# Three-pass products in attention's output projection, a one-pass causal bias, and earlier loads for the samples' step of the scan

## The chip, the cores and the metric

The kernel runs on one core of a Trainium2 chip. The metric is the device time of one execution in microseconds (us). TensorE (PE) multiplies, VectorE (DVE), ScalarE (ACT) and GpSimd (POOL) work element by element, and SyncE (SP) issues most of the DMAs. An execution under the profiler has a span, from its first to its last instruction, and a device time that is a little longer.

## The reference

One inference step of a two-layer decoder trunk for 1024 prompt tokens and 8 samples of 4 tokens, 1056 tokens in all, with a width of 1024. Cut to what the change touches:

```python
# layer 0: differential attention (4 heads, two maps each) and a convolution module side by side
s = einsum('bqhmd,bkhmd->bhmqk', qi, k) * scale
s = where(kpos[None, :] <= qpos[:, None], s, -inf)            # causal bias
pr = softmax(s); att = pr[:, :, 0] - lam * pr[:, :, 1]
o = einsum('bhqk,bkhe->bqhe', att, v)
o = rmsnorm(o, subln) * (1 - lam_init)                        # by head, 512 channels in all
c = silu(layernorm(conv(...) + conv_b))                       # 512 channels
h = h + concat([o, c]) @ w_out_ab                             # output projection, 1024 x 1024
h = h + swiglu(rmsnorm(h))
# layer 1: RWKV-7; for the prompt a scan in chunks of 64 tokens, for the samples one step of 4 tokens
S = S * d + sa * b + v * k ; y = S r                          # samples start from state_wkv
h = h + rwkv_out @ rwkv_wo ; h = h + swiglu(rmsnorm(h)) ; y = rmsnorm(h)
```

All arrays but the page table are 32-bit floats.

## The kernel before

Activations lie with channels on the 128 partitions and tokens along the free axis: `hT` holds 8 tiles of 1056 tokens, worked on in three chunks of 352 (`TC`). The program is a list of stages; each is a block with one hand-written instruction list per engine, ordered by semaphores, and no engine passes the end of a block before the others.

A product of two 32-bit operands stands in the program as one matmul and in the trace as two records. In the FFN, the combined input projection and the queries, keys and values the operands are split instead: ACT copies the operand to a rounded type (F32R, the tiles `..._hi`), another engine subtracts that from the operand (`..._lo`), and three matmuls per tile of the contraction (hi x hi, hi x lo, lo x hi) replace the one; each is one record.

Three stages matter here.

- `attention` (prefix `att`): 32 units of one head and 128 queries. For unit u+1 PE computes two maps of scores (L902), adds the causal bias to the diagonal block of each with a product of the identity and the constant `causal` (L905, 128x128, 32-bit), does a share of the samples' attention, transposes unit u's probabilities (L914), and multiplies them with the values (L925). DVE takes the maxima (L1033) and mixes the two maps (L1041 to L1047); ACT copies the transposes out (L1139), then computes the exponentials of the next unit (L1129).
- `finish_mix` (prefix `fw`): per chunk, DVE and ACT normalize the heads (`mixT`, in the trace `a_qT`) and the convolution (`convT`, in the trace `a_glu`), with sums by PE (L1222, L1230, L1237); then PE projects eight output tiles m (L1250: eight matmuls over k), DVE adds each to the residual (L1375), ACT squares it (L247) for the next norm. The normalization of chunk n+1 is spread over the eight units of chunk n: for instance logs and roots (L1294, L1301, two table loads) at m = 3 on ACT, the products with the roots at m = 4 on DVE, gates (L1306) at m = 5. SP loads all of `w_out`, eight tiles of 512 KB, then the residual `x`.
- `prompt_chunks` (prefix `ch`) and after it `sample_chunk` (prefix `sc`): the scan over 16 chunks, then the samples' step. SP loads the step's inputs (L2309) and eight state tiles (L2311) at the head of `sample_chunk`; PE begins with four groups of small products of these inputs and one of masked results (L2328 to L2346), then multiplies the states (L2354, 128 matmuls), while POOL decays the states (L2321).

## Time and profile before

| | us |
|---|---|
| median of 3 runs (3480.76 to 3488.69) | 3485.49 |
| the profiled execution | 3489.72 |
| its span | 3488.0 |
| `attention`, from PE's first scores on | 301.7 to 522 |
| `finish_mix`, until the projection starts | 522 to 542 |
| `finish_mix`, projection | 542 to 675 |
| end of the scan's matmuls | 2393.2 |
| `sample_chunk` | 2394 to 2452 |

The device time is 1.7 us above the span. The chain that the page prints holds nothing but the last norm, so what bounds the kernel is read from the stages: where PE runs without a gap, its own pace; where it waits, the last wait.

### The profile page before, as it was taken

The numbers are of one execution on the slowest core, as the hardware profiler recorded it, in microseconds if no ns is written. First come the engines' busy times: TensorE is split into PE (matmuls) and PEld (weight loads), VectorE is DVE, ScalarE is ACT, GpSimd is POOL, SyncE is SP. The second block draws the span as 40 slices with busy tenths as digits, with TensorE's granted clock in tenths as the row PEclk, the third lists the DMA queues.
The fourth block names the chain that finished last, engine by engine and source line by source line (L and its number), as shares of the span: only waits on it lengthen the run. The fifth ranks groups of instructions, "written<-read, shape, count | busy, mean of one in ns | idle before, by whom it ended". The sixth has DMA issues, their size and how long they took to land. (4 is left out here: it accounts for less than half of the span.)

```text
span 3488.0 us, 65674 instructions
## 1 busy us (share of the span) xinstructions
PE 3270.0 (94%) x28910; PEld 2815.5 (81%) x28910; DVE 1215.9 (35%) x2093; ACT 886.7 (25%) x1633; POOL 540.9 (16%) x435
## 2 busy tenths in 40 slices
PE   8997888899999999799999799998888999999997
PEld 6995455599999999764666699997355999999996
DVE  5885542321111211524454444442333311112114
ACT  4122434321111111201545223221322311111112
POOL 1342110012222222100010111111000112222121
PEclk9999999999999999899999899997698999999998
DMA  2234532011111111021233422221300111111112
GB/s 103 64 77 134 156 111 98 25 43 43 49 43 46 52 37 50 30 81 51 95 123 121 100 49 49 49 49 37 130 0 25 41 39 55 37 52 52 34 52 68
DMA packets 176270, 222.40 MB, mean 64 GB/s; under 512 B 104915, under 2 KB 126164, under 8 KB 175476
## 3 DMA queue, kind: packets, MB, share of 16 engines
q1 hardware_dynamic: 163556, 174.42, 17.2%
q0 software_dynamic: 12432, 43.80, 3.4%
q8 instruction: 229, 3.75, 0.4%
q14 instruction: 53, 0.43, 0.0%
HBM read 180.63 MB, written 37.55 MB: 63 GB/s over the span
## 5 line engine op out<-in xcount | busy, mean ns | idle before, releaser
L2794 PE MATMUL f_out<-f_u_hi,f_weights_hi 128*128 128x352 f32 x2112 | 687.1, 325 | 26.0 <-POOL f_weights_lo L2769 25.2
L2795 PE MATMUL f_out<-f_u_lo,f_weights_hi 128*128 128x352 f32 x2112 | 680.1, 322 | 0.0
L2796 PE MATMUL f_out<-f_u_hi,f_weights_lo 128*128 128x352 f32 x2112 | 679.5, 322 | 0.0
L2769 POOL TENSOR_TENSOR f_weights_lo<-f_weights,f_weights_hi 128x1024 fp32r<-128x1024 f32 (+2 forms) x168 | 323.1, 1924 | 1660.2 <-ACT f_weights_hi L2816 1660.2
L1609 PE MATMUL rf_out<-rf_mixed,rf_weights 128*128 128x352 f32 (+2 forms) x1344 | 411.5, 464 | 17.4 <-DVE rf_mixed L1785 17.4
L2794 PEld LDWEIGHTS f_out<-f_u_hi,f_weights_hi 128*128 128x128 f32 x2112 | 398.4, 189 | 31.9 <-POOL f_weights_lo L2769 26.9
L2795 PEld LDWEIGHTS f_out<-f_u_lo,f_weights_hi 128*128 128x128 f32 x2112 | 399.3, 189 | 0.0
L2796 PEld LDWEIGHTS f_out<-f_u_hi,f_weights_lo 128*128 128x128 f32 x2112 | 398.3, 189 | 0.0
L1609 PEld LDWEIGHTS rf_out<-rf_mixed,rf_weights 128*128 128x128 f32 (+2 forms) x1344 | 245.7, 185 | 178.2 <-issue 48.1
L2877 DVE TENSOR_TENSOR f_product<-f_out,f_gate 128x352 f32<-128x352 f32 x132 | 69.1, 525 | 860.4 <-PE f_out L2796 857.7
L2794 PE MATMUL f_out<-f_inner_hi,f_weights_hi 128*128 128x352 f32 x1056 | 342.2, 324 | 4.0 <-DVE f_inner_lo L2888 4.0
L2795 PE MATMUL f_out<-f_inner_lo,f_weights_hi 128*128 128x352 f32 x1056 | 340.1, 322 | 0.0
L2796 PE MATMUL f_out<-f_inner_hi,f_weights_lo 128*128 128x352 f32 x1056 | 339.7, 322 | 0.0
L2816 ACT ACTIVATE f_weights_hi<-f_weights 128x1024 fp32r<-128x1024 f32 (+2 forms) x168 | 146.2, 870 | 404.5 <-PE f_out L2796 400.6
L2881 DVE TENSOR_TENSOR all_hT<-f_out,all_hT 128x352 f32<-128x352 f32 x240 | 125.7, 524 | 326.8 <-PE f_out L2796 326.5
L2794 PEld LDWEIGHTS f_out<-f_inner_hi,f_weights_hi 128*128 128x128 f32 x1056 | 199.3, 189 | 4.5 <-issue 4.5
L2795 PEld LDWEIGHTS f_out<-f_inner_lo,f_weights_hi 128*128 128x128 f32 x1056 | 199.5, 189 | 0.0
L2796 PEld LDWEIGHTS f_out<-f_inner_hi,f_weights_lo 128*128 128x128 f32 x1056 | 199.1, 189 | 0.0
L2837 ACT ACTIVATE f_inner_hi<-f_product 128x352 fp32r<-128x352 f32 x132 | 65.6, 499 | 410.1 <-DVE f_product L2877 410.1
L2831 ACT ACTIVATE f_gate<-f_out 128x352 f32<-128x352 f32 x132 | 60.9, 465 | 366.7 <-PE f_out L2796 366.7
L287 DVE SCALAR_TENSOR_TENSOR conv_acc<-a_glu,all_vectors,conv_acc 128x1024 f32<-128x1024 f32 x116 | 149.3, 1287 | 3.4 <-PEq L319 0.3
L2551 PE MATMUL hw_out<-c_yT,hw_weights 128*128 128x352 f32 x384 | 119.9, 470 | 9.0 <-DVE all_hT L2634 9.0
(374 smaller groups left out, 4746.1 us busy)
## 6 DMA issues: line engine op xcount, KB each, us to landing
f_weights<-in_w_gu SPq DMA_DIRECT2D x88, 512.0 KB, 3.5
f_weights<-in_w_down SPq DMA_DIRECT2D x48, 256.0 KB, 2.6
rf_weights<-in_w_rkv SPq DMA_DIRECT2D x24, 512.0 KB, 4.2
f_weights<-in_w_down SPq DMA_DIRECT2D x32, 320.0 KB, 2.9
all_hT<-in_cache_k SPq DMA_DIRECT2D x32, 256.0 KB, 4.9
all_hT<-in_cache_k POOLq DMA_DIRECT2D x32, 256.0 KB, 4.2
all_hT<-in_cache_v SPq DMA_DIRECT2D x32, 256.0 KB, 4.1
all_hT<-in_cache_v POOLq DMA_DIRECT2D x32, 256.0 KB, 4.2
```

Of the source, the lines that this page charges most:

```text
L287: dve.scalar_tensor_tensor(dst, src, w, acc[:], ALU.mult, ALU.add).then_inc(tap, 1)
L1609: mm = pe.matmul(out[rows, :TC], w[:, k], x[:, k, chunk(n)], start=(k == 0), stop=(k == KD - 1))
L2551: mm = pe.matmul(out[w % 2][:, :TC], w_o[:, m, k * P:(k + 1) * P], yT[:, k, cols], start=(k == 0), stop=(k == KD - 1))
L2769: pool.tensor_tensor(lo[:, s, :w], raw[:, s, :w], hi[:, s, :w].bitcast(F32), ALU.subtract).then_inc(lo_ready, 1)
L2794: pe.matmul(out, hi[:, s, w], x_hi, start=(k == 0), stop=False)
L2795: pe.matmul(out, hi[:, s, w], x_lo, start=False, stop=False)
L2796: last = pe.matmul(out, lo[:, s, w], x_hi, start=False, stop=(k == parts - 1))
L2816: act.activation(hi[:, s, :w], raw[:, s, :w], ACT.Copy).then_inc(hi_ready, 1)
L2831: act.activation(gate[:, n], banks[0][n][:, :TC], ACT.Silu).then_inc(evacuated[0], 1)
L2837: act.activation(fh[:, t % FF_RING, chunk(n)], prod[:, n], ACT.Copy).then_inc(f_hi, 1)
L2877: dve.tensor_tensor(prod[:, n], banks[1][n][:, :TC], gate[:, n], ALU.mult).then_inc(evacuated[1], 1)
L2881: dve.tensor_tensor(out, banks[s][n][:, :TC], out, ALU.add).then_inc(evacuated[s], 1)
```

## The change

1. In `finish_mix` the weights are loaded tile by tile into two slots (`raw`), split by ACT (`weights_hi`) and POOL into whole hi and lo copies (16 tiles of 512 KB in SBUF that stay for all three chunks), and the eight parts of a chunk are split by ACT (`parts_hi`) and DVE (`parts_lo`) into a ring of 12 tiles. The projection's eight matmuls become 24 in F32R. SP loads tiles 0 and 1, then `x`, then each further tile as soon as POOL is done with its slot.
2. In `attention` the identity and the causal constant are copied to F32R tiles by ACT at the head of the stage, and the bias is a product of these.
3. The samples' inputs and states get rooms in a stage around both `prompt_chunks` and `sample_chunk`; the states use input slots of the scan's chunks 13 and 14, and SP issues all loads in `prompt_chunks`, behind the last chunk's inputs.

```diff
@@ attention
+        one_r, causal_r = st.sb("one_rounded", [P, P], F32R), st.sb("causal_rounded", [P, P], F32R)
+                    if u == 0:
+                        pe.wait_ge(mask_ready, 2)
                     for m in range(2):
-                        pe.matmul(S[m][:, i * P:nk], K.ident, K.causal, start=False, stop=True).then_inc(scored[m], 1)
+                        pe.matmul(S[m][:, i * P:nk], one_r[:], causal_r[:], start=False, stop=True).then_inc(scored[m], 1)
+                act.activation(one_r[:], K.ident, ACT.Copy).then_inc(mask_ready, 1)
+                act.activation(causal_r[:], K.causal, ACT.Copy).then_inc(mask_ready, 1)
                 exps(0)
@@ finish_mix, SP
                 for m in range(KD):
-                    sp.dma_start(w_out[:, m], A["w_out"][m]).then_inc(weights_in, 16)
-                sp.dma_start(hT[:], A["x"]).then_inc(reloaded, 16)
+                    if m >= 2:
+                        sp.wait_ge(w_lo, m - 1)
+                    sp.dma_start(raw[:, m % 2], A["w_out"][m]).then_inc(weights_in[m % 2], 16)
+                    if m == 1:
+                        sp.dma_start(hT[:], A["x"]).then_inc(reloaded, 16)
@@ finish_mix, POOL
+                for m in range(KD):
+                    pool.wait_ge(w_hi, m + 1)
+                    pool.tensor_tensor(wl[:, m], raw[:, m % 2], wh[:, m].bitcast(F32), ALU.subtract).then_inc(w_lo, 1)
@@ finish_mix, PE, project(w)
-                    if w == 0:
-                        pe.wait_ge(weights_in, 16 * KD)
-                    if m == 0:
-                        pe.wait_ge(head_normed, AH * (n + 1))
-                        pe.wait_ge(gated, BT * (n + 1))
+                    if n == 0:
+                        pe.wait_ge(w_lo, m + 1)
                     if w >= 2:
                         pe.wait_ge(added, w - 1)
                     for k in range(KD):
-                        mm = pe.matmul(out[w % 2][:, :TC], w_out[:, m, k * P:(k + 1) * P], part(k)[:, chunk(n)],
-                                       start=(k == 0), stop=(k == KD - 1))
+                        q = n * KD + k
+                        if m == 0:
+                            pe.wait_ge(part_lo, q + 1)
+                        at, c = q % PART_RING, slice(k * P, (k + 1) * P)
+                        pe.matmul(out[w % 2][:, :TC], wh[:, m, c], xh[:, at], start=(k == 0), stop=False)
+                        pe.matmul(out[w % 2][:, :TC], wh[:, m, c], xl[:, at], start=False, stop=False)
+                        mm = pe.matmul(out[w % 2][:, :TC], wl[:, m, c], xh[:, at], start=False, stop=(k == KD - 1))
+                        if m == KD - 1 and k < KD - 1:
+                            mm.then_inc(part_free, 1)
@@ finish_mix, ACT
+                def weights_hi(m):
+                    act.wait_ge(weights_in[m % 2], 16 * (m // 2 + 1))
+                    act.activation(wh[:, m], raw[:, m % 2], ACT.Copy).then_inc(w_hi, 1)
+                def parts_hi(n, ks):   # waits for head_normed or gated, and for part_free
+                        act.activation(xh[:, q % PART_RING], part(k)[:, chunk(n)], ACT.Copy).then_inc(part_hi, 1)
                 for w in range(NCH * KD):
                     n, m = divmod(w, KD)
+                    if n == 0 and m + 2 < KD:
+                        weights_hi(m + 2)
...
+                        if m == 6:
+                            parts_hi(n + 1, range(AHEAD))
+                        if m == 7:
+                            parts_hi(n + 1, range(AHEAD, KD))
                     act.wait_ge(added, w + 1)
@@ finish_mix, DVE: parts_lo(0) before the loop, parts_lo(n + 1) at m = 6 (four) and m = 7 (four), ahead of the unit's add
+                        dve.wait_ge(part_hi, q + 1)
+                        dve.tensor_tensor(xl[:, q % PART_RING], part(k)[:, chunk(n)], xh[:, q % PART_RING].bitcast(F32),
+                                          ALU.subtract).then_inc(part_lo, 1)
@@ prompt_chunks, SP (and the same loads taken out of sample_chunk)
+                ahead.load_inputs(sp, scratch)
+                for c in (NC - 3, NC - 2):
+                    for B in groups:
+                        sp.wait_ge(B.out_products, out_product(c, "Y"))
+                    ahead.load_states(sp, A, c)
                 for B in groups:
                     sp.wait_ge(B.s_ready, NC)
```

ACT's list at the head of `finish_mix`, up to the second chunk's first squares (`fw_stat` are the logs and roots, `a_glu` at L1306 and L1340 the gates). Before:

```order
L1279 ACTIVATE fw_squares<-a_qT 128x352 x4
L1286 ACTIVATE fw_squares<-a_glu 128x352 x4
L1294 ACT_TABLE_LOAD
L1294 ACTIVATE fw_stat<-fw_heads,all_constants 128x352 x4
L1296 ACTIVATE fw_stat<-fw_var,all_constants 128x352
L1301 ACT_TABLE_LOAD
L1301 ACTIVATE fw_stat<-fw_stat 128x352 x5
L1306 ACT_TABLE_LOAD
L1306 ACTIVATE a_glu<-a_glu,all_vectors 128x352 x4
L1279 ACTIVATE fw_squares<-a_qT 128x352 x4
```

The same list, now:

```order
L1313 ACTIVATE fw_squares<-a_qT 128x352 x4
L1345 ACTIVATE fw_weights_hi<-fw_weights 128x1024
L1320 ACTIVATE fw_squares<-a_glu 128x352 x4
L1345 ACTIVATE fw_weights_hi<-fw_weights 128x1024
L1328 ACT_TABLE_LOAD
...
L1340 ACTIVATE a_glu<-a_glu,all_vectors 128x352 x4
L1355 ACTIVATE fw_parts_hi<-a_qT 128x352 x4
L1355 ACTIVATE fw_parts_hi<-a_glu 128x352 x4
L1345 ACTIVATE fw_weights_hi<-fw_weights 128x1024
L1313 ACTIVATE fw_squares<-a_qT 128x352 x4
```

Two weight copies stand ahead of the first logs, and eight part copies and a third weight copy between the gates and the next squares.

SP's list from the scan's last chunk on, before:

```order
L1971 DMA ch_v_in<-scratch_v 128x8x64
L1974 DMA out_wkv_p<-ch_S 128x256 x2
L1961 UNCONDITIONAL_BRANCH
L2306 UNCONDITIONAL_BRANCH
L2309 DMA sc_b<-scratch_b 128x8x32
L2309 DMA sc_ar<-scratch_a 128x8x32
L2309 DMA sc_ar<-scratch_r 128x8x32
L2309 DMA sc_k<-scratch_k 128x8x32
L2309 DMA sc_v<-scratch_v 128x8x32
L2311 DMA sc_states<-in_state_wkv 128x512 x8
```

The same list, now (the branches are the end of the scan's block and the start of the samples'; rows that repeat are left out):

```order
L2066 DMA c_v_in<-scratch_v 128x8x64
L2036 DMA c_b<-scratch_b 128x8x32
...
L2036 DMA c_v<-scratch_v 128x8x32
L2040 DMA c_b_in<-in_state_wkv 128x512
...
L2040 DMA c_v_in<-in_state_wkv 128x512
L2074 DMA out_wkv_p<-ch_S 128x256 x2
L2056 UNCONDITIONAL_BRANCH
L2406 UNCONDITIONAL_BRANCH
L2410 DMA out_wkv_s<-sc_states_new 128x512 x8
```

The 13 loads moved over the end of the block and ahead of the stores of the prompt's last state.

## Rows read from the trace of the kernel before

**Rows 1.** The page, part 1: busy time of each engine, share, instructions

```profile
PE 3270.0 (94%) x28910; PEld 2815.5 (81%) x28910; DVE 1215.9 (35%) x2093; ACT 886.7 (25%) x1633; POOL 540.9 (16%) x435
```

**Rows 2.** Stretches: length; busy PE, PEld, DVE, ACT, POOL (records); clock; DMA; GB/s

```profile
301.50:522.00 220.50, 183.65 (x1188) 108.29 (x1188) 110.00 (x262) 79.72 (x198) 36.34 (x59) 0.93 0.44 138
542.00:675.00 133.00, 131.68 (x438) 83.67 (x438) 35.48 (x77) 40.98 (x76) 0.00 (x0) 0.99 0.02 9
1000.00:1100.00 100.00, 100.00 (x631) 100.00 (x630) 17.82 (x35) 15.31 (x23) 22.96 (x12) 1.00 0.18 53
2393.30:2400.00 6.70, 0.00 (x0) 0.00 (x0) 0.00 (x0) 0.35 (x1) 0.00 (x0) 0.65 0.73 125
2400.00:2408.00 8.00, 3.87 (x162) 3.57 (x164) 4.89 (x13) 0.66 (x2) 0.06 (x1) 0.50 0.71 244
2455.00:2530.00 75.00, 64.37 (x122) 28.12 (x121) 22.81 (x43) 27.27 (x47) 0.00 (x0) 0.62 0.30 115
```

**Rows 3.** Timeline of PE in the projection: start, length, instruction

```profile
579.20 2.53 PE L1250 MATMUL fw_out<-a_qT,fw_weights 128*128 128x352 f32 x8
...
583.93 2.53 PE L1250 MATMUL fw_out<-a_qT,fw_weights 128*128 128x352 f32 x8
```

**Rows 4.** Groups by form: out<-in, shape, count; busy, mean ns; idle before

```profile
L2769 POOL TENSOR_TENSOR f_weights_lo<-f_weights,f_weights_hi 128x1024 fp32r<-128x1024 f32 x88 | 211.0, 2398 | 1180.4 <-ACT f_weights_hi L2816 1180.4
...
L2816 ACT ACTIVATE f_weights_hi<-f_weights 128x1024 fp32r<-128x1024 f32 x88 | 92.5, 1051 | 92.9 <-PE f_out L2796 89.1 <-DMA f_weights<-in_w_gu 3.9
...
L2837 ACT ACTIVATE f_inner_hi<-f_product 128x352 fp32r<-128x352 f32 x132 | 65.6, 499 | 410.1 <-DVE f_product L2877 410.1
...
L2888 DVE TENSOR_TENSOR f_inner_lo<-f_product,f_inner_hi 128x352 fp32r<-128x352 f32 x132 | 61.3, 520 | 0.0
```

**Rows 5.** Timeline of ACT ahead of the projection: table load for the logs; first gates

```profile
531.19 1.28 ACT L1294 ACT_TABLE_LOAD   x1
...
539.48 2.39 ACT L1306 ACTIVATE a_glu<-a_glu,all_vectors 128x352 f32<-128x352 f32 x4
```

**Rows 6.** Timeline of PE: the projection's first unit

```profile
542.02 4.21 PE L1250 MATMUL fw_out<-a_qT,fw_weights 128*128 128x352 f32 x8 [8.16 <-ACT a_glu L1306]
546.06 2.53 PE L1250 MATMUL fw_out<-a_glu,fw_weights 128*128 128x352 f32 x8
```

**Rows 7.** DMA issues: count, KB each, median us from issue to landing

```profile
f_weights<-in_w_gu SPq DMA_DIRECT2D x88, 512.0 KB, 3.5
...
all_hT<-in_x SPq DMA_DIRECT2D x1, 4224.0 KB, 19.7
```

**Rows 8.** Timeline of PE in attention: bias, samples' selection, values

```profile
425.21 0.71 PE L905 MATMUL att_scores<-all_constants 128*128 128x128 f32 x4
425.76 0.96 PE L988 MATMUL att_sample_bank<-all_constants,att_sample_out 128*128 128x16 f32 x8
...
427.98 1.80 PE L925 MATMUL att_out<-att_attT,a_values 128*128 128x128 f32 x14 [0.45 <-ACT att_attT L1139]
```

**Rows 9.** Waits in attention (310 to 522): total, times, longest

```profile
DVE att_nmax L1033 <- PE att_scores L905: 24.8, 14, 3.4
...
PEld att_turned L914 <- DVE att_prob L1047: 5.7, 7, 1.0
```

**Rows 10.** Timeline of PE in the samples' step, with idle before and its end

```profile
2400.08 1.08 PE L2328 MATMUL sc_b_ar<-sc_ar,sc_b 64*32 64x64 f32 x32 [6.85 <-DMA sc_v<-scratch_v]
...
2407.92 13.82 PE L2354 MATMUL sc_s_ar<-sc_ar,sc_states 64*64 64x8 f32 x256 [4.05 <-DMA sc_states<-in_state_wkv]
```

**Rows 11.** Timeline of SP: its first DMA in the samples' step

```profile
2394.14 0.38 SPq L2309 DMA_DIRECT2D sc_b<-scratch_b  x1
```

**Rows 12.** Timeline of POOL and DVE in the scan: DVE beside POOL, and alone

```profile
2335.45 1.24 POOL L1990 TENSOR_TENSOR ch_k_end<-ch_k_in,c_chunk_decay 128x512 f32<-128x512 f32 x1
...
2334.68 2.29 DVE L2220 TENSOR_TENSOR ch_XT<-ch_DT,all_constants 128x256 f32<-128x256 f32 x2
...
2361.83 0.75 DVE L2220 TENSOR_TENSOR ch_XT<-ch_DT,all_constants 128x256 f32<-128x256 f32 x2
```

More of the change, by code:

```diff
@@ L1179, in _ @@
                             sample_out(HB + (p - 51) // 3)
+PART_RING = 12
 def finish_mix(nc, mixT, convT, K, vec, hT, rstd, A):
     with Stage(nc, "fw") as st:
-        w_out = st.sb("weights", [P, KD, KD * P])
+        raw = st.sb("weights", [P, 2, KD * P])
+        wh, wl = st.sb("weights_hi", [P, KD, KD * P], F32R), st.sb("weights_lo", [P, KD, KD * P], F32R)
+        xh, xl = st.sb("parts_hi", [P, PART_RING, TC], F32R), st.sb("parts_lo", [P, PART_RING, TC], F32R)
         sq = st.sb("squares", [P, 2 * BT, TC])
@@ L1199, in finish_mix @@
         projected, added = st.sem("projected"), st.sem("added")
-        reloaded, weights_in = st.sem("residual_reloaded"), st.sem("weights_loaded")
+        reloaded, weights_in = st.sem("residual_reloaded"), [st.sem(f"weights_loaded{s}") for s in range(2)]
+        w_hi, w_lo = st.sem("weights_hi_ready"), st.sem("weights_lo_ready")
+        part_hi, part_lo, part_free = st.sem("part_hi_ready"), st.sem("part_lo_ready"), st.sem("part_free")
+        AHEAD = PART_RING - KD
         sub = vec[:, VEC.at["subln"]]
@@ L1362, in _ @@
                 normalize(0)
+                parts_lo(0, range(KD))
                 dve.wait_ge(reloaded, 16)
@@ L1372, in _ @@
                             normalize(n + 1)
+                        if m == 6:
+                            parts_lo(n + 1, range(AHEAD))
+                        if m == 7:
+                            parts_lo(n + 1, range(AHEAD, KD))
                     dve.wait_ge(projected, w + 1)
@@ L2277, in sample_chunk @@
         updates = (PA, KA, VB, KT)
-        ins, states = st.sem("inputs_loaded"), st.sem("states_loaded")
+        ins, states = ahead.loaded, ahead.states_loaded
         ends, decayed = st.sem("ends_ready"), st.sem("states_decayed")
@@ L2307, in _ @@
             def _(sp):
-                for n, dst in (("b", b_in[:]), ("a", ar[:, :, 0]), ("r", ar[:, :, 1]), ("k", k_in[:]), ("v", v_in[:])):
-                    sp.dma_start(dst, scratch[n][:, :, TP:].rearrange("q p t -> p q t")).then_inc(ins, 16)
-                for q in range(PAIRS):
-                    sp.dma_start(S[:, q], A["state_wkv"][q]).then_inc(states, 16)
                 for q in range(PAIRS):
@@ L2659, in rwkv_layer @@
             yT = s2.sb("yT", [P, KD, T])
-            prompt_chunks(nc, el, yT, K, cst, scratch, O)
-            sample_chunk(nc, el, yT, K, cst, A, scratch, O)
+            with Stage(nc, "c3") as s3:
+                ahead = SampleInputs(s3)
+                prompt_chunks(nc, el, yT, ahead, K, cst, A, scratch, O)
+                sample_chunk(nc, el, yT, ahead, K, cst, O)
             finish_heads(nc, yT, hT, rstd, lora, lora_g2, bonus_stored, K, vec, A, scratch)
```

60 lines of the change are left out of this document (51 added, 9 removed).

## The prediction

> **What bounds the kernel now.** The page's first part shows PE busy for 94% of the span and no other engine over 35% [rows 1]. That average is not enough, so I read the three stages of the change one by one. In the projection PE is busy for 131.68 of 133.00 us at a granted clock of 0.99 [rows 2]: PE alone sets this stage, and what one unit costs there counts in full. In attention PE is busy for 183.65 of 220.50 us [rows 2]: PE is the largest share, but there are gaps, in which a faster product can vanish. In the samples' step PE waits 6.85 us for the inputs and, after four microseconds of work, 4.05 us for the states [rows 10], with nothing else in flight: these are bare DMA waits.
>
> **The projection's passes.** A unit is eight products over k. Two units' first halves start at 579.20 and 583.93 [rows 3], so a unit takes 4.73 us, 0.296 per record with 16 records. The three-pass form of the same shapes, operands and order already runs in the FFN: 631 records in 100.00 us of unbroken PE time [rows 2], 0.1585 each. A unit has 24 of them, 3.80 us. Saved: 0.93 x 24 units = 22.2 us, all on the path.
>
> **What the split adds there.** Weights: eight ACT copies at 1.05 us and eight POOL subtractions at 2.40 [rows 4]; parts: 24 ACT copies at 0.50 and 24 DVE subtractions at 0.52 [rows 4], 13 us on either engine. In the projection ACT is busy for 40.98 and DVE for 35.48 of 133 us [rows 2], so there is room in sum; what counts is the order.
>
> At the head: the first weight copy falls into ACT's wait for the centred convolution. The second stands between the squares and the logs, and the logs began at 531.19 with no gap before them [rows 5]: the chain to the gates moves by 1.05 us. The gates ended at 541.87 (539.48 + 2.39 [rows 5]), and PE began at 542.02 [rows 6]. Now a part copy (0.50) and a part subtraction (0.52) stand between, then the parts follow each other by at most half a microsecond. Start later by 1.05 + 0.50 + 0.52 = 2.1 us. PE's first eight records take 4.04 us, to 546.06 [rows 6], where eight take 2.37 in a full run: 1.7 us go to the clock. That stays, and with two microseconds more idle time before it could double: 0 to 1.7 us more.
>
> In the first chunk: tile m+2 is copied by ACT at the head of unit m's list, behind the square of unit m-1. It may use its slot once POOL is done with tile m; it then needs 3.5 us to land [rows 7], 1.05 and 2.40. Two slots give (3.5 + 1.05 + 2.4)/2 = 3.5 us per tile against 3.80 per unit, and the first three units have the next chunk's sums (2.37 us each) behind them besides. Tiles 2 and 3 are queued behind `x`, which took 19.7 us from issue to landing with eight tiles ahead of it [rows 7]; with two tiles ahead, at the same rate (5.2 MB instead of 8.3), it lands near 537 and tiles 2 and 3 by 540, before ACT asks for them at 546. The tightest place is tile 6: ACT copies it behind the logs and roots of chunk 1 (two table loads and ten logs and roots; at the head from 531.19 to the gates' table load near 538.2, 7.0 us [rows 5]). Written out from these durations, POOL has it ready 0.6 us before PE wants it. The parts of the next chunk, at m = 6 and 7, hold DVE's add back by some 3 us; PE asks for that add a unit later, with 0.8 us to spare. So the cover is thin in two places; I charge 1.5 us for both and for the clock, with ends at 0 and 6 us.
>
> **A lock between DVE and POOL.** In the scan two DVE additions that read two SBUF tiles take 2.29 us while POOL multiplies (its second instruction runs from 2335.45 for 1.24 us, and both engines end together, at 2336.7 and 2337.0) and 0.75 us alone [rows 12]: 0.77 us lost by each. The Trainium skill (SBUF — State Buffer, Who interferes with whom) says more: a DVE instruction with two SBUF inputs and a GpSimd instruction that reads SBUF exclude each other, and the second is blocked for the whole of the first. By that rule a 2.40 us subtraction would hold back a DVE product by up to its own length. The two agree in direction; the row measures only POOL instructions of about 1.2 us, and the price below for the longer ones is a rival.
>
> **The causal bias.** Four records (two products) take 0.55 us before the next instruction, from 425.21 to 425.76 [rows 8]. The trace has no rounded product of 128 columns. Below: a 32-bit record of 128 columns costs (1.80 - 0.28)/13 = 0.117 us in the values' product [rows 8], and if a rounded pass is half of one, as about holds at 352 columns (0.1585 to 0.296), it costs 0.058, so 0.12 for the pair. Above: as much as a pass of 352 columns, 0.1585, so 0.32 for the pair; and no saving at all if another wait ends last. I take 0.27 for the pair, a little above the 32-bit record's pace, which is the nearest row: 0.28 us saved per unit. The Trainium skill (TensorE: Matmul & The Clock Gate, Back-to-back issue gap) gives 81 ns for a product of 128 columns in a stream; by that, an estimate, the pair is 0.16 and the saving 0.39, and the sum would be 2.3 us lower. How much is on the path: DVE sat waiting for the bias in 14 of 32 units, and PE waited for the mixed probabilities in 7 [rows 9]; those 7 lose the gain, in the rest the transposes and the exponentials behind them move up. I count two thirds: 32 x 0.28 x 2/3 = 6 us, with ends at 0 and 32 x (0.55 - 0.12) = 14. The two copies at the head (about 0.3 us each, an estimate from ACT's 0.50 for 352 columns) lie beside PE's first scores, 0.7 us; without that cover, 0.6 us once.
>
> **The samples' loads.** SP's first DMA of the stage was issued at 2394.14 [rows 11], so that is when the block opens; PE began at 2400.08 [rows 10]. With the inputs there, PE begins at about 2394.4: 5.7 us. The second wait, 4.05 us, goes whole, if the last three state tiles have landed: they are issued when chunk 14's outputs are done, with chunk 15's solve, state and outputs still to come. The loads stand in SP's queue behind the last chunk's inputs and ahead of the stores of the prompt's state, which wait for chunk 15 anyway. Late next is DVE: its two products for the chunk's ends read two SBUF tiles, and POOL's eight decays (about 1.1 us each, by the same shape in [rows 12]) now start with them; one lost decay each moves the mask of the first result by up to 2 us, of which PE has 1 to spare: +1, with ends 0 and 5 (POOL holding on for five of its eight). The clock fell during the idle stretch (0.65 on average over 6.7 us, so about two microseconds after the scan's end) and stood at 0.50 for the products that followed [rows 2]. If the idle stretch is one microsecond long, these products, 3.87 us of PE [rows 2], run at the higher level: -1.9. Ends: 0, and -8.8 if the states' product (13.82 us [rows 10]) also ran at 2.4 GHz, for which nothing speaks, since 13.8 us of it without a gap did not raise the clock. Sum of this part: -5.7 - 4.05 + 1 - 1.9 = -10.7.
>
> **Sum.** -22.2 + 2.1 + 1.5 - 6 - 10.7 = -35.3 us on 3489.72, the profiled execution (span 3488.0): 3454.4. That execution lies 4.2 us above the median of the runs, 3485.49; against the median: **3450**.
>
> **Rivals.**
> *The bias gives nothing and the clock in the samples' step stays low.* For it: attention's gaps, and a granted clock of 0.93 there [rows 2], which less work on the array may lower. Against: DVE's 24.8 us of waiting for exactly this product. 3450 + 6 + 1.9 = 3458. Chance 0.17.
> *POOL blocks DVE in the first chunk, by the lock's rule.* Each of the six subtractions inside the projection holds back an add by its 2.40 us, and PE a unit later: 6 x 2.4 = 14 us, and the samples' products wait for POOL to the bound above, +4: 3450 + 18 = 3468. Against: PE has two banks, so an add has a unit of slack. Chance 0.12. [...]
> *The products save more:* the bias near 14 us and the states' product partly at the higher clock: 3450 - 8 - 4 = 3438. Chance 0.13.
> *The clock stays at 1.2 GHz in the projection, and the kernel is slower.* If PE waits shortly in each unit for a part, a weight tile or an add, the clock may stay at the lower level, as in the output projection of the second layer, where PE, busy for 64.37 of 75 us, was granted 0.62 [rows 2]. A pass at half the clock takes somewhat less than twice 0.1585, say 0.30, a unit 7.2 us, and 24 x 3.4 = +82 us: 3532. It decides from the point where 35/82, 43% of the projection, runs at the lower level. Against: the stage's waits are one or two in 24 units by the schedule above. Chance 0.04.
> *The split doesn't do what it says*, because PE waits for weight tiles through all of chunk 0 (say 8 us a unit, the serial path of land, copy and subtract with ACT's other work): 8 x 3.5 = 28 us back, 3478. Chance 0.03.
>
> **How the numbers follow.** The forecast has 0.51, its own range 3442 to 3457. The cases from 3438 to 3468 hold 0.93, and the unknown costs reach about as far (all good ends together 3433, all bad 3467), so the range is 3434 to 3468. About 0.2%, 7 us, is what a measurement of this kernel can tell from no change. Faster by more: all cases but the slow clock, and a part of the serial one: 0.94; within: 0.02; slower: 0.04.
>
> **What would show it.** Right: projection records 0.159 us apart and units of 3.80; no wait of PE for weights_lo or parts_lo beyond the first unit; PE's first projection record 2 us later after the stage's start than before; bias pairs near 0.27 us; attention some 214 us long; no DMA wait in the samples' step, PE starting within half a microsecond of the block. Wrong: a granted clock clearly under 0.97 in the projection; rows in which PE waits for POOL or for an add in units 2 to 8; an attention stage of the old length; DVE's products in the samples' step ending with POOL's eighth decay.

## The result

The changed kernel takes 3449.39 us (median of 4 runs, 3448.62 to 3450.16), the kernel before 3484.24 (4 runs, 3480.76 to 3488.69): a ratio of 0.9896 with a 95% interval of 0.9881 to 0.9911, or 34.85 us by the medians. The forecast was 3450.

The profiled executions differ by more, by 41.1 us (spans 3488.0 and 3446.9): that of before lies 5.5 us above its median. So the stages of these two traces alone don't say what each part is worth, and the experiments' traces are needed beside them.

The first part of the page of after answers to [rows 1]: PE has 37 us less to do, DVE, ACT and POOL have some 20 us more each.

```profile
PE 3233.1 (94%) x29038; PEld 2824.9 (82%) x29038; DVE 1235.3 (36%) x2117; ACT 904.9 (26%) x1667; POOL 562.8 (16%) x443
```

Stretches of after, columns as in [rows 2]: the projection's first 17 passes; the rest of it; the samples' first products; the product of their states.

```profile
532.89:538.00 5.11, 5.11 (x17) 5.11 (x18) 5.11 (x9) 4.50 (x11) 2.08 (x1) 0.50 0.00 0
538.00:644.60 106.60, 105.38 (x611) 98.97 (x611) 42.73 (x89) 48.24 (x90) 12.58 (x6) 1.00 0.07 21
2367.00:2370.90 3.90, 2.43 (x162) 2.14 (x162) 3.90 (x7) 0.38 (x1) 3.90 (x4) 1.00 0.02 4
2370.90:2384.50 13.60, 13.60 (x259) 13.58 (x257) 6.45 (x7) 0.28 (x1) 5.90 (x5) 0.51 0.01 4
```

The second row is the projection as forecast: PE busy for 105.38 of 106.60 us at a granted clock of 1.00 (2.4 GHz). The first row is five microseconds at 0.50 (1.2 GHz) behind PE's wait at the head. The last row is the states' product at 0.51, as long as before [rows 10].

In the timeline of PE in after (start, length, instruction) a pass takes 0.16 us, as in the FFN, where [rows 3] had two records of 0.296. Behind a sum with 32-bit operands the first pass seems to take 0.43, from 547.64 to 548.07; there are seven such places in the stage. It is no added cost: this pass starts 0.03 us behind the sum's last record (its eight records take from 545.55 to 547.64, 2.09 us, where eight at 0.296 make 2.37). The sum and the first pass together take 2.52 us, and their two prices add up to 2.53.

```profile
538.88 0.32 PE L1282 MATMUL fw_out<-fw_parts_lo,fw_weights_hi 128*128 128x352 f32 x1
539.04 0.32 PE L1283 MATMUL fw_out<-fw_parts_hi,fw_weights_lo 128*128 128x352 f32 x1
539.23 2.63 PE L1252 MATMUL fw_mean<-a_glu,all_constants 128*128 128x352 f32 x8
...
545.55 2.53 PE L1260 MATMUL fw_heads<-fw_squares,all_constants 128*128 128x352 f32 x8
547.64 0.59 PE L1281 MATMUL fw_out<-fw_parts_hi,fw_weights_hi 128*128 128x352 f32 x1
548.07 0.32 PE L1282 MATMUL fw_out<-fw_parts_lo,fw_weights_hi 128*128 128x352 f32 x1
...
565.47 0.32 PE L1283 MATMUL fw_out<-fw_parts_hi,fw_weights_lo 128*128 128x352 f32 x1
565.98 0.40 PE L1281 MATMUL fw_out<-fw_parts_hi,fw_weights_hi 128*128 128x352 f32 x1 [0.19 <-DVE all_hT L1444]
566.21 0.32 PE L1282 MATMUL fw_out<-fw_parts_lo,fw_weights_hi 128*128 128x352 f32 x1
```

The last three rows are one of PE's short waits in this stage. Its idle time is 0.19 us, but the two passes take 0.74 us from 565.47 to 566.21 instead of 0.32: the wait costs 0.42.

Read from the timelines, the lengths of the stages in the profiled execution of every kernel that follows (us). Attention: from PE's first scores to the next stage's first squares. Head: on to the projection's first pass. Projection: on to the FFN's first product. Samples: from the end of the scan's last product to the first product of the output stage. Front: on to that stage's first output product, in code that no kernel here changes.

| kernel | attention | head | projection | samples | front |
|---|---|---|---|---|---|
| before | 221.29 | 19.04 | 143.98 | 58.53 | 68.07 |
| after | 210.25 | 21.67 | 125.70 | 48.33 | 64.49 |
| bias alone | 209.15 | 19.76 | 144.13 | 58.19 | 64.58 |
| passes alone | 218.34 | 20.94 | 125.05 | 58.62 | 65.11 |
| loads alone | 216.97 | 19.04 | 143.82 | 46.91 | 64.44 |
| after, no bias | 201.17 | 20.94 | 125.55 | 48.58 | 65.18 |
| after, decays late | 213.23 | 21.67 | 125.48 | 48.31 | 64.46 |
| after, PE kept busy | 210.05 | 21.67 | 125.25 | 47.60 | 68.65 |
| after, head in another order | 214.87 | 18.08 | 128.83 | 48.42 | 65.12 |
| after, states first | 213.03 | 21.65 | 125.46 | 49.21 | 66.29 |
| after, additions early | 209.37 | 21.67 | 124.26 | 48.45 | 68.66 |
| after, PE busy, additions early | 214.00 | 21.65 | 121.31 | 47.21 | 65.18 |
| the same and the copy early | 209.35 | 20.73 | 121.64 | 47.13 | 64.58 |

Each cell is one execution, and the columns show how much a stage moves without any change to it. Attention with the 32-bit bias is 217.0 to 221.3, with the rounded one 209.2 to 214.9. The front is 64.4 to 66.3 or 68.1 to 68.7, with the old code and with the new. Its windows in before and in after, 13 us behind the stage's first product (columns as above), show what differs:

```profile
2464.70:2471.20 6.50, 4.65 (x9) 1.90 (x8) 2.13 (x4) 1.92 (x4) 0.00 (x0) 0.67 1.03 418
```

```profile
2427.20:2433.70 6.50, 3.50 (x10) 1.27 (x8) 3.65 (x7) 2.85 (x6) 0.00 (x0) 1.00 1.03 420
```

The clock stood at 1.00 one such window longer in after, and DVE and ACT got on with more in it. In the other traces the length goes with the clock of the same window: 0.67 to 0.71 in the three long fronts, 0.85 in the one of 66.29 us, 1.00 in the rest. Two of the long ones have the whole change in them. So the 3.6 us that the front is shorter in the trace of after are no gain of the change.

### The profile page after: what moved, and what is told of

Read it like the earlier page. It is cut to its first block and busy times, and to the rows that moved or that the text cites. A ratio compares the mean times of both kernels' runs of the same rounds, so it can differ in the third digit from the quotient of the medians.

```text
span 3446.9 us, 66014 instructions
## 1 busy us (share of the span) xinstructions
PE 3233.1 (94%) x29038; PEld 2824.9 (82%) x29038; DVE 1235.3 (36%) x2117; ACT 904.9 (26%) x1667; POOL 562.8 (16%) x443
## 3 DMA queue, kind: packets, MB, share of 16 engines
q8 instruction: 230, 3.77, 0.5%
## 5 line engine op out<-in xcount | busy, mean ns | idle before, releaser
L1678 PE MATMUL rf_out<-rf_mixed,rf_weights 128*128 128x352 f32 (+2 forms) x1344 | 411.4, 464 | 17.4 <-DVE rf_mixed L1854 17.4
```

Source lines behind the costliest of these rows:

```text
L1678: mm = pe.matmul(out[rows, :TC], w[:, k], x[:, k, chunk(n)], start=(k == 0), stop=(k == KD - 1))
```

## The experiments

**The three parts, each alone.** Each kernel is the one before with one part of the diff (the parts as listed in the section on the change):

```
attention:        pe.matmul(S[m][:, i * P:nk], one_r[:], causal_r[:], start=False, stop=True)
finish_mix:       wh x xh, wh x xl, wl x xh   in place of   w_out x part
prompt_chunks:    ahead.load_inputs(sp, scratch) ... ahead.load_states(sp, A, c)
```

> The kernel before with the causal bias alone changed (two rounded copies and the product of them). Theory A, the prediction's: 0.28 us less of PE in each of 32 units, two thirds of it on the path, -6 us; attention from its first scores to the next stage's first squares 221.3 -> 215, device time 3478. Theory B, from the traces of before and after (221.29 and 210.25 us): the whole product is on the path, 32 x 0.26 = 8.3, and the other 2.7 us of that difference are time at the lower clock, which falls differently from run to run; 213 us in the stage, device time 3476. Theory C: the 11 us of the two traces are all the bias; 210 us in the stage in this run too, device time 3473.

Measured: 3476.09 us (median of 12 runs) beside 3483.22 for the kernel before in 17 runs, ratio 0.9978 (0.9969 to 0.9987), so -7.7 us (-10.8 to -4.5). The time is that of theory B; the stage of 209.15 us is that of theory C, but by the table one execution of this stage can't tell them apart.

> The kernel before with the output projection alone changed (weights and parts split, 24 rounded passes a unit). Theory A, the prediction's sum for this stage: -22.2 + 2.1 + 1.5 = -18.6, device time 3465.6. Theory B, from the two traces: the stage from its first squares to the next stage's first product goes from 163.02 to 147.37, -15.7, because the first pass behind each sum's 32-bit product costs 0.43 instead of 0.16 (6 times) and the first products run longer at the lower clock; device time 3468.5. In both, the projection begins 2 to 2.6 us later after the stage's start.

Measured: 3462.91 us, ratio 0.9943 (0.9929 to 0.9957), so -19.9 us (-24.7 to -15.0). The stage, head and projection together, is 145.99 us, 17.0 less, between the two theories. The reason that theory B gives for the first passes doesn't hold (see the rows above).

> The kernel before with the samples' loads alone moved into the scan. Theory A, the prediction's: -10.7, device time 3473.5. Theory B, by the two traces: from the scan's last product to the output stage's first product 58.6 -> 48.3, -10.2, and nothing behind it; device time 3474. Theory C: the 3.6 us by which the front of the output stage was shorter in the trace of after (68.0 -> 64.5) come with this change; device time 3470.5 and 64.5 us there. By B that front is 68 or 64.5 whichever way the clock fell in the profiled run.

Measured: 3472.00 us, ratio 0.9963 (0.9950 to 0.9976), so -12.9 us (-17.4 to -8.4); 11.6 us in the stage. The front is 64.44 us here, but 64.58 and 65.11 also where the loads were not moved: theory C falls.

Each part does in its own stage what it does in the whole, within the spread of the columns. The three gains sum to 40.5 us where the whole gains 34.9, but each has an interval of 3 to 5 us to both sides, and the means of the stages add up to 34.6 (next section). There is no sign that one part spoils another, though a loss of a few microseconds would not show.

**How much of the bias product is on the path.** The changed kernel without it:

```diff
...
-                        pe.matmul(S[m][:, i * P:nk], one_r[:], causal_r[:], start=False, stop=True).then_inc(scored[m], 1)
...
+                            if c + w == nk:
+                                mm.then_inc(scored[m], 1)
```

> The changed kernel with the causal bias left out altogether (the scores signal themselves; later tokens are not masked, and that part of the computation is missing). It measures how much of the bias product is on the path: its pair took 0.28 to 0.37 us before the next product in the trace of after, some 0.30. If the whole product is on the path, 32 x 0.30 = 9.6 us less, device time 3440. If two thirds are, 6.4 less, 3443. If other waits end last once the product is short (DVE's maxima, ACT's exponentials), within 2 us of 3449.

Measured: 3439.14 us (3436.11 to 3442.83), 10.3 less than after, and attention 201.17. Against the mean of the nine executions with the rounded bias, 211.5, that is 10.3 us less too; against the shortest and the longest of them it is 8.0 and 13.7. Of after's 32 pairs, all but the first, behind which PE waits, give a price: a pair takes 0.37 us before the next product in 22 of 31 places, and 0.28 at best, in four; here one of each:

```profile
420.41 0.44 PE L909 MATMUL att_scores<-att_causal_rounded,att_one_rounded 128*128 128x128 f32 x2
420.69 1.01 PE L992 MATMUL att_sample_bank<-all_constants,att_sample_out 128*128 128x16 f32 x8
...
427.18 0.44 PE L909 MATMUL att_scores<-att_causal_rounded,att_one_rounded 128*128 128x128 f32 x2
427.55 0.64 PE L980 MATMUL att_sample_bank<-all_hT,att_sample_attT 128*32 128x512 f32 x4
```

32 x 0.37 = 11.8, of which 10.3 are gone from the stage. So most of the product is on the path: nearly all of it by the means, though by the spread of the executions 8 us, two thirds of it, are not excluded. Two rows of the waits in attention fit that, of after and of the kernel without the bias (total, times, longest):

```profile
DVE att_nmax L1037 <- PE att_scores L909: 22.8, 14, 3.3
PEld att_turned L918 <- DVE att_prob L1051: 8.9, 10, 1.3
```

```profile
DVE att_nmax L1035 <- PE att_scores L904: 17.2, 13, 2.8
PEld att_turned L916 <- DVE att_prob L1049: 14.7, 13, 1.7
```

As the product shrinks, DVE's wait for the scores goes from 24.8 [rows 9] to 22.8 and 17.2 us, and PE's wait for DVE's probabilities from 5.7 to 8.9 and 14.7. The second does grow as the prediction feared, but slower than the product shrinks.

**What the first unit of the projection waits for.** In the trace of after POOL's subtraction of a weight tile falls on DVE's additions of the convolution's bias for the next chunk (the first row is the same four additions at the head of the stage, with POOL idle):

```profile
511.31 1.33 DVE L1395 TENSOR_SCALAR a_glu<-a_glu,all_vectors 128x352 f32<-128x352 f32 x4
...
535.72 3.46 DVE L1395 TENSOR_SCALAR a_glu<-a_glu,all_vectors 128x352 f32<-128x352 f32 x4
...
535.92 2.44 POOL L1243 TENSOR_TENSOR fw_weights_lo<-fw_weights,fw_weights_hi 128x1024 fp32r<-128x1024 f32 x1 [12.40 <-ACT fw_weights_hi L1345]
```

The additions take 2.13 us more beside POOL's 2.44. The Trainium skill (SBUF — State Buffer, Who interferes with whom) says that DVE instructions like these (tensor_scalar) can run in a mode with two ports, that in this mode they contend with GpSimd, and that whichever comes second is blocked for the whole of the first; the trace agrees to 0.3 us, 2.13 against 2.44. Yet PE, which needs these additions for its next sum, came to it just as they ended (539.23 in the timeline above, no idle time ahead of the row). Three runs show what covered them.

PE kept busy in its wait at the head, with products whose result is not used:

```diff
                 variances(0)
+                for _ in range(38):
+                    pe.matmul(mean[:, :P], K.ones, K.ident, start=True, stop=True)
```

> The changed kernel with 38 further products (constants, 128 columns, 32-bit, result not used) put on PE between the last sum of the first chunk and the projection, where PE waits some 10 us in the trace of after; by the 0.117 us of a record of 128 columns they take 76 x 0.117 = 8.9 us. Theory A: the 5.1 us of passes 0.293 apart at the projection's head are the cost of the wait alone; with PE busy ahead of it the passes are 0.16 apart from the first on, 2.3 us less, device time 3447. Theory B: the slow passes have another cause (weights or parts that come late), and nothing changes. Theory C: the products overrun the wait and the projection starts later, up to 3 us slower.

Measured: 3447.70 us (3445.80 to 3452.53); the projection 125.25. The clock did what theory A says, but the gain is not there. PE and the engines beside it in this run:

```profile
533.87 0.40 PE L1281 MATMUL fw_out<-fw_parts_hi,fw_weights_hi 128*128 128x352 f32 x1 [1.57 <-DVE fw_parts_lo L1422]
534.10 0.32 PE L1282 MATMUL fw_out<-fw_parts_lo,fw_weights_hi 128*128 128x352 f32 x1
...
536.69 3.45 DVE L1397 TENSOR_SCALAR a_glu<-a_glu,all_vectors 128x352 f32<-128x352 f32 x4
...
540.20 2.63 PE L1252 MATMUL fw_mean<-a_glu,all_constants 128*128 128x352 f32 x8 [2.23 <-DVE a_glu L1397]
```

The passes are 0.16 apart from the start, where the first row of after's stretches had 17 in 5.11 us. The first unit is done 4.1 us after its start instead of 6.3, and then PE waits 2.23 us for the additions that POOL holds up: the sum begins 6.33 us after the projection's start, as in after (6.34).

Those additions moved to the head of the stage, where DVE waits for the first mean, without the unused products and with them:

```diff
-                shift(0)
+                for n in range(NCH):
+                    shift(n)
                 centre(0)
...
-                        if m == 0:
-                            shift(n + 1)
```

> The changed kernel with DVE's additions of the convolution's bias for chunks 1 and 2 moved to the head of the stage, and nothing else. Theory A: the slow first passes and the slow additions hide each other; with the first unit as slow as before PE waits for the additions 0.8 us in the trace of after, and that is all there is to gain: 125.5 -> 124.7 us from the projection's first pass to the next stage's first product, device time 3449. Theory B: DVE, held by POOL, costs PE more than its waits show (adds that come late in the units behind): 2 us or more, device time 3447.

Measured: 3446.34 us (3439.58 to 3447.27); the projection 124.26, 1.2 us less than the mean of 125.45 in the five kernels that leave this stage as it is in after. The wait of 0.8 us that the expectation names is that for the third chunk's additions, which stood behind part subtractions in DVE's list; the blocked ones of the second chunk cost PE nothing here.

> The changed kernel with the 38 unused products on PE ahead of the projection and, besides, DVE's additions of the convolution's bias for chunks 1 and 2 moved to the head of the stage, where DVE waits 5.2 us for the first mean. With the unused products alone the first unit's passes were 0.16 apart, but PE then waited 2.23 us for these additions, which took 3.45 us beside POOL's subtraction where the first chunk's took 1.33 alone. Theory A: the slow additions are what took the gain; without them PE goes from the first unit into the means without a wait, and the projection up to the next stage's first product takes 123.2 instead of 125.5 us, device time 3447. Theory B: another wait ends last in the next unit (weight tiles, which POOL gives 2.4 us after ACT's copy), and 125.3 us remain.

Measured: 3445.72 us (3442.82 to 3448.22); the projection 121.31, 4.1 us less. One edit gives 0.2, the other 1.2, both together 4.1: the slow clock and the blocked additions hid each other. Of the 4.1, 2.4 are the faster first unit (3.90 us to the sum behind it instead of 6.34) and 1.2 what the early additions give alone. The other 0.5 lie behind the projection's last product, mostly in PE's wait for the first weights of the FFN. No edit touches that wait, and that stretch is 13.6 to 14.1 us long in the kernels with this stage as in after and 13.45 here.

ACT's second weight copy, in addition, behind the first and ahead of the convolution's squares (with 34 unused products instead of 38):

```diff
                 weights_hi(0)
+                weights_hi(1)
                 conv_squares(0)
-                weights_hi(1)
```

> As the run with the unused products (34 of them) and the early additions, and ACT's second weight copy directly behind the first, ahead of the convolution's squares, where ACT waits 1.4 us in the trace of after. Theory A: the copy's 1.05 us stands on the path to the projection's start as the prediction had it; the projection begins 20.6 us after the stage's first squares instead of 21.67, with 123.2 us to the next stage's first product, device time 3446. Theory B: the second tile lands too late for that place and holds the convolution's squares back by as much: 21.6 us again.

Measured: **3442.50 us** (3440.33 to 3443.48), ratio to before 0.9885 (0.9868 to 0.9902). The four runs of after are all above 3448, but its ratio to before, 0.9896 (0.9881 to 0.9911), overlaps with this one, and kernels that save nothing in these stages had medians from 3446.11 to 3452.53: the times alone don't show a gain over after. The stages do. The head is 20.73 instead of 21.67, as theory A has it, with the first mean as slow as in after. ACT's timeline there shows the copies in its waits, with the squares still waiting for DVE:

```profile
512.71 1.06 ACT L1347 ACTIVATE fw_weights_hi<-fw_weights 128x1024 fp32r<-128x1024 f32 x1 [1.42 <-DMA fw_weights<-in_w_out]
513.99 1.06 ACT L1347 ACTIVATE fw_weights_hi<-fw_weights 128x1024 fp32r<-128x1024 f32 x1 [0.23 <-DMA fw_weights<-in_w_out]
516.77 1.36 ACT L1322 ACTIVATE fw_squares<-a_glu 128x352 f32<-128x352 f32 x3 [1.72 <-DVE a_glu L1403]
```

By head and projection this version saves 5.0 us against the trace of after; the rest of the 6.9 between the medians can't be told from the stages' own spread.

Another order of ACT's list at the head, without the early additions:

```diff
                 weights_hi(0)
+                weights_hi(1)
                 conv_squares(0)
-                weights_hi(1)
                 logs(0)
                 roots(0)
-                gates(0)
-                parts_hi(0, range(KD))
+                parts_hi(0, range(AH))
+                for c in range(BT):
+                    gates(0, (c,))
+                    parts_hi(0, (AH + c,))
```

> The changed kernel with ACT's list at the head of the stage in another order: the second weight copy directly behind the first, ahead of the convolution's squares, where ACT waits 1.4 us in the trace of after; the heads' part copies ahead of the gates; each gate followed by its own part copy. Theory A, the prediction's chain (weight copy 1.05, gates, part copy 0.50, part subtraction 0.52 in a row ahead of PE): the copy's 1.05 us goes, and PE begins as soon as the first head is split, 2.9 us before it does in after (18.8 instead of 21.7 us after the stage's first squares), with the convolution's parts ready when PE comes to them: device time 3446.5. Theory B: PE begins earlier but waits for the convolution's parts, which come a table load and a gate later, and nothing or 1 us is left.

Measured: 3450.83 us (3446.90 to 3460.53). The projection begins 3.6 us earlier (18.08), of which 0.7 are the first mean at a higher clock and not the edit, and takes 3.4 us longer than the mean of 125.45: theory B. PE's waits in its first unit and behind it:

```profile
534.72 0.63 PE L1281 MATMUL fw_out<-fw_parts_hi,fw_weights_hi 128*128 128x352 f32 x1 [7.20 <-DVE fw_parts_lo L1422]
...
540.01 0.43 PE L1281 MATMUL fw_out<-fw_parts_hi,fw_weights_hi 128*128 128x352 f32 x1 [0.17 <-DVE fw_parts_lo L1422]
...
541.11 0.43 PE L1281 MATMUL fw_out<-fw_parts_hi,fw_weights_hi 128*128 128x352 f32 x1 [0.36 <-DVE fw_parts_lo L1422]
...
544.45 0.86 PE L1252 MATMUL fw_mean<-a_glu,all_constants 128*128 128x352 f32 x2 [2.60 <-DVE a_glu L1397]
```

Half a microsecond goes to the convolution's parts, which ACT can't deliver sooner in either order, and 2.60 to the same additions. A first instruction that starts earlier is worth nothing while the last of its inputs comes at the same time.

**What holds the samples' step.** In the trace of after DVE's two products for the chunk's ends run beside POOL's decays, and PE waits for the mask behind them; then it stops once more, for "issue":

```profile
2366.95 1.04 POOL L2417 TENSOR_TENSOR sc_states_decayed<-c_b_in,c_chunk_decay 128x512 f32<-128x512 f32 x1 [19.07 <-POOLq L2056]
2366.97 0.65 PE L2424 MATMUL sc_b_ar<-c_ar,c_b 64*32 64x64 f32 x32 [1.04 <-PEq L2056]
2366.97 1.31 DVE L2546 TENSOR_TENSOR sc_b_end<-c_b,c_chunk_decay 128x256 f32<-128x256 f32 x1 [3.37 <-PEq L2056]
...
2370.00 0.45 PE L2442 MATMUL sc_d_x<-sc_D,sc_DT 32*32 32x32 f32 x30 [1.18 <-DVE sc_DT L2538]
...
2370.74 0.22 PE L2442 MATMUL sc_d_x<-sc_D,sc_DT 32*32 32x32 f32 x2 [0.29 <-issue]
```

PE starts with the block and finds its inputs there (PEq L2056 in the rows is PE's branch at the end of the scan's block); a group of 32 records takes 0.65 us instead of 1.08 [rows 10], at a clock of 1.00 instead of 0.50. Two runs go after the waits. POOL held back until DVE has the ends:

```diff
                 pool.wait_ge(states, 16 * PAIRS)
+                pool.wait_ge(ends, 2)
```

> The changed kernel with POOL's eight decays of the samples' states held back until DVE has made its two products for the chunk's ends. In the trace of after these two took 1.31 and 1.26 us beside POOL's decays, where they took 0.43 and 0.42 in the trace of before with POOL idle, and PE then waited 1.18 us for DVE's mask. Theory A, the prediction's lock: without the overlap the two products take 0.43 us again, PE's wait goes, the samples' stage is 1.2 us shorter (47.3 -> 46.1 from its first product to the output stage's first), device time 3448. Theory B: DVE's later products are held back by POOL just as much, and PE waits as long: no change. Theory C: without the wait PE's clock doesn't fall to 1.2 GHz behind it, and the states' product (13.6 us at 0.50) takes about half: 8 us less, device time 3441.

Measured: 3452.53 us (3449.04 to 3452.84), the samples' stage 48.31 against 48.33. DVE is not held back any more, and something else takes its place:

```profile
2371.05 0.42 DVE L2547 TENSOR_TENSOR sc_b_end<-c_b,c_chunk_decay 128x256 f32<-128x256 f32 x1 [3.15 <-PEq L2056]
...
2372.83 0.45 PE L2443 MATMUL sc_d_x<-sc_D,sc_DT 32*32 32x32 f32 x30
...
2375.02 0.22 PE L2443 MATMUL sc_d_x<-sc_D,sc_DT 32*32 32x32 f32 x2 [1.74 <-issue]
```

DVE's two products take 0.42 us each, PE doesn't wait for the mask any more, and stops two records before the group's end for 1.74 us, in which the profile shows nothing that it waits for. None of the three theories had that.

The product of the states ahead of the masked one:

```diff
-                (the product of D and DT, 32 records)
                 for q in range(PAIRS):       # S[q] x ar, 256 records
...
                 mm.then_inc(made["WY"], 1)
+                (the product of D and DT)
```

> The changed kernel with the product of the states put ahead of the small product of the masked results in the samples' stage, so that PE has no wait between its first products and the states' (1.18 + 0.29 us in the trace of after, behind which the granted clock went from 1.00 to 0.50). Theory A: that wait makes the clock fall; without it the states' product (256 records in 13.6 us at 0.50) runs at the higher level for all or most of its length, at a pace up to twice as fast: 5 to 7 us less, plus 1.5 for the wait itself, device time 3442. Theory B: the clock falls during these short products all the same (8 columns each), and only the wait goes: 1.5 us less, device time 3448. Theory C: the records cost the same at both levels, 13.6 us at 1.00 as well; 3448 too, but with a granted clock of 1.00 in the rows.

Measured: 3446.11 us (3442.36 to 3451.53), the samples' stage 49.21, no shorter. PE goes straight into the states, and stops there:

```profile
2368.17 1.09 PE L2444 MATMUL sc_s_ar<-c_ar,c_b_in 64*64 64x8 f32 x31
2370.40 0.22 PE L2444 MATMUL sc_s_ar<-c_ar,c_b_in 64*64 64x8 f32 x1 [1.14 <-issue]
```

No theory had this either. In these three traces the stop comes 158 or 159 records behind the block's start, whatever the instruction there is, and ends 3.77, 3.97 and 4.02 us after PE's first record. Three others of the ten kernels with the moved loads have it there too (at 158, 158 and 161 records). But it is not tied to that place or to that time: without the bias it comes at 222 records, in the kernel with the copy early at 91 (0.10 us) and again at 218, in the one with PE busy and additions early at 83 and 210, and in the one with PE kept busy alone not at all. The stop without the bias, 6.9 us after PE's first record:

```profile
2362.48 0.17 PE L2448 MATMUL sc_s_ar<-c_ar,c_k_in 64*64 64x8 f32 x1 [1.47 <-issue]
```

The second one with the copy early, 6.6 us after it:

```profile
2366.80 0.49 PE L2451 MATMUL sc_s_ar<-c_ar,c_k_in 64*64 64x8 f32 x6 [1.31 <-issue]
```

That PE had no instructions there is what "issue" suggests; no run tested it, and the cause of the stop is open.

The clock falls without that stop too. In the run with PE kept busy at the projection there was none here, only PE's wait of 0.89 us for the mask, and two stretches of the states' product, with PE busy throughout, were (columns as above)

```profile
2370.93:2372.00 1.07, 1.07 (x45) 1.07 (x38) 1.07 (x2) 0.28 (x1) 1.07 (x2) 1.00 0.00 0
2372.50:2378.00 5.50, 5.50 (x108) 5.50 (x107) 5.40 (x5) 0.00 (x0) 4.85 (x4) 0.50 0.01 3
```

Each kernel has some wait of PE in this block ahead of the fall, so what the clock would do without any was not seen.

## Why the prediction was right

By its own steps. The third column is the trace of before to that of after; the last compares the means of all kernels of the table that have the stage as in before and as in after (the head: at the same level of clock in the first sum; the front is the same code in all of them, so 0).

| step | predicted | two traces | all kernels (mean) |
|---|---|---|---|
| bias | -6 (0 to -14) | -11.0 | -7.4 |
| head of the stage | +2.1 | +2.6 | +1.9 |
| passes and first chunk | -22.2 + 1.5 | -18.3 | -18.5 |
| samples' step | -10.7 | -10.2 | -10.6 |
| front of the output stage | 0 | -3.6 | 0 |
| sum | -35.3 | -40.5 | -34.6 |

(Ahead of attention another 0.7 us lie between the two traces, in unchanged code; the scan is 0.1 longer in after, and this gives the 41.1.)

The mechanism held step by step, but that the total came out within 1 us of the forecast is luck: the projection gave 2.2 us less than its terms, the bias by the means 1.4 more, and the spread of attention alone, 5.7 us, is larger than either.

- **The passes** were right in kind and price, 0.160 us each against 0.1585, and the clock was 1.00. The term that was mis-sized is the 1.5 us charged for the first chunk and the clock: 22.2 - 18.5 = 3.7 are missing. The trace has them. The pass's own 0.0015 x 576 makes 0.9. The first unit takes 6.34 us to the sum behind it where 24 x 0.16 would be 3.84; that is 2.5 lost to the clock instead of the 1.7 in before, so 0.8. Three waits of PE make 2.0, counted from start to start of its passes: 1.1 for the third chunk's additions (0.82 idle) and 0.9 for two adds (0.2 idle each).
- **The head** moved by the copy and the two splits: from the convolution's squares to the gates 10.10 to 11.05 us, from the gates to PE 2.54 to 3.48. The other 0.7 us of the two traces is the first mean at the lower clock, which "bias alone" has too (19.76), without any split.
- **Weight tiles and late adds.** PE waited for no weight tile at all, so the first of the two thin places held. It waited 0.2 us each for two adds, one of them in the first chunk, which by its letter was among the signs of being wrong; the 0.8 us to spare were not there, and the price was 0.9 in all.
- **The rival with the lock** has its mechanism in the trace: additions of 1.33 us become 3.46 beside POOL, four products of 2.07 become 4.21. What fell is its price. Of POOL's six subtractions in the stage only two met such work of DVE: three found DVE idle, and one ran beside DVE's products that read a sum in PSUM (541.91), which took 1.82 us there and 1.82 in the next chunk without POOL. None of the adds, which the rival has held back by each of the six, ran beside a subtraction. PE waited 0.2 us for an add behind the second of the two, and not at all for the first. The first was covered by the slow first passes, which the prediction had not counted as a cover: with the passes at full clock it alone costs 2.2. For the second the banks' unit of slack, as the prediction argued, fits the short wait; no run took it away.
- **The bias** came out near its value through two errors. The pair of 0.55 us [rows 8] was the shortest kind: in 31 places its median is 0.64, and the rounded pair's 0.37, not 0.27; the difference is 0.27 all the same. The share on the path is by the means not two thirds but nearly all of it: 7.4 of 32 x 0.27 = 8.6, and 10.3 of 11.8 when the rest is taken away. That the seven units in which PE waited would lose their gain was too careful, if the means hold; the interval of the bias alone (-10.8 to -4.5) would allow two thirds.
- **The samples' step** was right by its parts: no DMA wait, PE at work 0.02 us after POOL's start in the block, its first groups at 0.65 us, DVE's ends at 1.3 us beside POOL. Late next is DVE's mask, as said, but directly behind it the stop for issue, which no trace of a kernel with the old loads shows. Mask and stop together cost 1.5 us instead of the 1 charged, and the higher clock gave 1.3 instead of 1.9 (PE's work ahead of the states takes 2.45 us instead of 3.79). The end of -8.8 is not reached because the clock falls within the first 3 us of the states' product.

## What to carry to other kernels

Where PE runs a stage without a gap, a cheaper instruction pays nearly in full, and the sum of one unit is a good forecast; the corrections to look for are at the start behind a wait, where the rows here lost more than the idle time. A single long step between two records can be a short step before it: price a stretch from end to end. Two delays that cover each other look like none: undo them together before calling one of them harmless. When a wait goes and the stage stays as long, look at the next record in the same trace before moving more work, and compare stages over several executions before calling a difference of a few microseconds a gain.

## What was not expected of the hardware

- The first rounded pass behind a 32-bit sum starts 0.03 us after the sum's last record instead of 0.296, and the next pass 0.43 later instead of 0.16, so that nothing is lost. The trace of before has such steps of 0.43 as well, 24 times in the stage of the queries, keys and values.
- A wait of PE costs more than its idle time: 0.42 us from pass to pass for 0.19 idle.
- PE's stop for "issue" after a block begins, 0.10 to 1.74 us long, in nine of ten traces, 83 to 222 records behind the block's start; six of them have it at 158 to 161.
- The 64x8 products of the states are granted 0.50 (1.2 GHz) though PE is busy for all of 5.50 us in the window shown; 32 of them took 0.96 us at 1.00 and 1.71 at 0.50.
- The granted clock of unchanged code falls at another point from one execution to the next: the front of the output stage is 64.4 to 66.3 us in ten of the profiled executions and 68.1 to 68.7 in three.
